# A hybrid attention and state-space encoder layer: the state products on four 64x64 array positions, four powers of C, and a negated row minimum in the softmax

### Which function is being tuned?

```python
proj = x @ w_in
q, k, v, u, g_att, g_ssm = split(proj)
def _s5_scan(u, ..., reverse):           # per group and direction
    lam_bar = exp(lam * dt); b_bar = ((lam_bar - 1) / lam)[..., None] * b
    bu = einsum("blgc,gpc->blgp", u, b_bar)
    states = scan of s[t] = lam_bar * s[t-1] + bu[t]     # backwards if reverse
    return einsum(states.real, c_re) - einsum(states.imag, c_im)
y_s = gelu(y_f + y_b + s5_d * u)
y_s = y_s * sigmoid(y_s @ w_glu + b_glu)
mix = (g_att * (attention(q, k, v) @ w_na_out) + g_ssm * (y_s @ w_s5_out)) @ w_out
h   = LN(alpha * x + mix)
out = LN(alpha * h + (silu(h @ w_gate) * (h @ w_up)) @ w_down)
```

### Which lines change?

Input products: the two directions now share an input group's rows (64) and write the two halves of a bank's partitions, so that four 64x64 positions are visited in turn where two were. Output products: the four tokens of a block with 16 channels make 64 columns, and position and bank are chosen by group and direction; a call now covers four tokens. The powers of C go from five to four, since the scanned state is now read one block later and the first power is shared; the skip term D is added to the lag matrix with an identity product instead of by VectorE. The output then lies in two banks in another order: ScalarE copies one bank (`cross_y`), VectorE adds the other (`finish`), and the sum goes out to memory and comes back in channel order (`store_y`, `load_y`). Each half of a bank is opened once with `start`. Rows of lambda powers are staged for four powers instead of three, the first of them partly from the sync queue. The softmax takes the minimum of the negated scores, which serves as bias for the exponential directly. The diff, cut to its core:

```diff
-        cp = at("cp", [P, 2, 2, TILES, Q + 1, 32], F32, 138)
+        cp = at("cp", [P, 2, 2, TILES, 2 * Q - 1, GC], F32, 138)
+        y4 = at("y4", [P, 2, 4, NB], F32, 156)
...
+        def y_bank(d):
+
+            return ps[WB][:, T:2 * T] if d else ps[YB][:, 0:T]
...
+                if c == 31:
+                    sp.wait_ge(lam_stored, 128)
+                    for d, j, n in ROWS_N:
+                        row = lam_dram[n - 1, 0, d, 1:2, :, :].rearrange("o q n -> o (q n)")
+                        sp.dma_start(lrow[64 + j:128:Q, d, :, :, :].rearrange("p q r n -> p (q r n)"),
+                                     row.to_broadcast([GC, 512])).then_inc(lrow_first, 16)
...
+            def store_y(f):
+
+                act.wait_ge(fin_step, f + 1)
+                for g in range(2):
+                    act.dma_start(y_dram[f, :, GC * g:GC * g + GC, :],
+                                  y4[64 * g:64 * g + 64, f % 2, :, :].rearrange("p q n -> p (q n)")).then_inc(y_stored, 16)
+
+            def cross_y(f):
+
+                act.wait_ge(y_done, f + 1)
+                if f >= 2:
+                    act.wait_ge(y_stored, 32 * (f - 1))
+                act.activation(y4[:, f % 2, :, :].rearrange("p q n -> p (q n)"), y_bank(1), ACT.Copy).then_inc(y_cross, 1)
+
+            def load_y(f):
+
+                act.wait_ge(y_stored, 32 * f + 32)
+                for q in range(4):
+                    act.dma_start(u[32 * q:32 * q + 32, f, :].rearrange("p (j n) -> p j n", j=Q),
+                                  y_dram[f, :, :, NB * q:NB * q + NB].rearrange("j r n -> r j n")).then_inc(y_loaded, 16)
...
+                        if j == 3:
+                            store_y(f - 1)
                         if j == 4:
                             attn_hi(f - 1)
+                        if j == 7:
+                            load_y(f - 1)
...
+                    if j == 10:
+                        cross_y(f)
...
-                    act.wait_ge(fin_step, KS)
-                    for b in range(2):
-                        uf = u[:, 4 * b:4 * b + 4, :]
-                        act.activation(uf, uf, ACT.Gelu_apprx_tanh).then_inc(gelu_done, 1)
+                    store_y(HEADS - 1)
+                if j in (1, 4):
+                    b = j // 4
+                    act.wait_ge(y_loaded, 256 * b + 256)
+                    uf = u[:, 4 * b:4 * b + 4, :]
+                    act.activation(uf, uf, ACT.Gelu_apprx_tanh).then_inc(gelu_done, 1)
                 if j == 2:
                     loop_copy(HEADS - 1, 5)
-                if j in (2, 3):
-                    b = j - 2
+                if j == 3:
+                    load_y(HEADS - 1)
+                if j in (2, 5):
+                    b = j // 5
                     act.wait_ge(gelu_done, b + 1)
                     act.activation(act8b[:, 4 * b:4 * b + 4, 0, :], u[:, 4 * b:4 * b + 4, :], ACT.Copy).then_inc(ys_hi, 1)
...
-                wide = lambda v: v.rearrange("p (t j n) -> p t j n", j=Q + 1, n=16)
+                wide = lambda v: v.rearrange("p (t j n) -> p t j n", j=Q, n=16)
                 cr, ci = (cn[:, f % 2, i, :, :].rearrange("p t (o n) -> p t o n", o=1)
-                          .to_broadcast([P, TILES, Q + 1, 16]) for i in range(2))
+                          .to_broadcast([P, TILES, Q, 16]) for i in range(2))
                 powers = [lk[:, i, :, TILES * f:TILES * f + TILES].rearrange("p j (t o) -> p t j o", o=1)
-                          .to_broadcast([P, TILES, Q + 1, 16]) for i in range(2)]
+                          .to_broadcast([P, TILES, Q, 16]) for i in range(2)]
...
             def finish(f):
 
-                dve.wait_ge(y_done, 2 * f + 2)
-                dve.scalar_tensor_tensor(out=u[:, f, :], in0=u[:, f, :], scalar=col[:, 72 + f:73 + f], in1=ps[YB][:, 0:T],
-                                         op0=ALU.mult, op1=ALU.add).then_inc(fin_step, 1)
+                y = y4[:, f % 2, :, :].rearrange("p q n -> p (q n)")
+                dve.wait_ge(y_cross, f + 1)
+                dve.tensor_tensor(y, y_bank(0), y, ALU.add).then_inc(fin_step, 1)
...
-                dve.scalar_tensor_tensor(out=S[:, :, 0:BAND], in0=ps[AB][:, 0:TT * BAND].rearrange("p (t n) -> p t n", t=TT), scalar=SCALE,
-                                         in1=bm[:, f % 2, :, :], op0=ALU.mult, op1=ALU.add).then_inc(soft_step, 1)
-                dve.wait_ge(soft_step, 3 * f + 1)
-                dve.tensor_reduce(sm[:, 0, :], S[:, :, 0:BAND], AX.X, ALU.max).then_inc(soft_step, 1)
-                dve.wait_ge(soft_step, 3 * f + 2)
-                dve.tensor_scalar(sm[:, 1, :], sm[:, 0, :], -1.0, None, ALU.mult).then_inc(soft_step, 1)
+                dve.scalar_tensor_tensor(out=S[:, :, 0:BAND], in0=ps[AB][:, 0:TT * BAND].rearrange("p (t n) -> p t n", t=TT), scalar=-SCALE,
+                                         in1=bm[:, f % 2, :, :], op0=ALU.mult, op1=ALU.subtract).then_inc(soft_step, 1)
+                dve.wait_ge(soft_step, 2 * f + 1)
+                dve.tensor_reduce(sm[:, 0, :], S[:, :, 0:BAND], AX.X, ALU.min).then_inc(soft_step, 1)
...
+                if f == 0:
+                    pe.wait_ge(d_landed, 16)
+                else:
+                    pe.wait_ge(fin_step, f)
                 pe.wait_ge(bs_turned, f + 1)
                 pe.wait_ge(c_spread, 2 * f + 2)
-                for d in range(2):
+                for g in range(2):
                     for r in range(2):
                         for q in range(4):
-                            c = cp[:, f % 2, r, 4 * d + q, 0:Q, :]
-                            mm = pe.matmul(ps[WB][32 * q:32 * q + 32, (0 if d else 96):(128 if d else 224)], bs[:, r, 4 * d + q, :],
-                                           c[:, ::-1, :] if d else c, start=d == 0 and r == 0, stop=d == 1 and r == 1,
-                                           skip_group_check=True)
+                            pe.matmul(ps[WB][32 * q:32 * q + 32, 0:7 * GC], bs[:, r, 4 * g + q, :], cp[:, f % 2, r, 4 * g + q, :, :],
+                                      start=g == 0 and r == 0, stop=False, skip_group_check=True)
+                for q in range(4):
+                    mm = pe.matmul(ps[WB][32 * q:32 * q + 32, 3 * GC:4 * GC], ident[:, 32 * q:32 * q + 32], dmat[:, f, :],
+                                   start=False, stop=True, skip_group_check=True)
...
-                for first in range(2):
-                    for n in range(8):
-                        q, r = n // 2, n % 2
-                        o = r * 4 * NB + q * NB
-                        for d in range(2):
-                            g = slice(64, 128) if first != d else slice(0, 64)
-                            ut = u4[g, f % 2, q, ::-1] if d else u4[g, f % 2, q, :]
-                            mm = pe.matmul(ps[VB + d][g, o:o + NB], wb[g, r, 4 * d + q, :], ut, start=True, stop=True)
-                            if first == 1 and n == 7:
-                                mm.then_inc(v_ready, 1)
-
-            def s5_out(f, d):
-
-                if d == 0:
-                    pe.wait_ge(tb_staged, 64 * f + 64)
-                    if f > 0:
-                        pe.wait_ge(fin_step, f)
-                    else:
-                        pe.wait_ge(uv_copied, 12)
-                    for j in range(Q):
-                        for q in range(4):
-                            pe.matmul(ps[YB][32 * q:32 * q + 32, j * NB:j * NB + NB], tb[:, q, j, :], u4[:, f % 2, q, :],
-                                      start=j == 0, stop=False, skip_group_check=True)
-                pe.wait_ge(s_ready, 2 * f + d + 1)
-                for j in range(Q):
+                for n in range(8):
+                    q, r = n // 2, n % 2
+                    o = r * 4 * NB + q * NB
+                    for g, d in ((0, 0), (1, 1), (0, 1), (1, 0)):
+                        h = slice(64 * g, 64 * g + 64)
+                        ut = u4[h, f % 2, q, ::-1] if d else u4[h, f % 2, q, :]
+                        mm = pe.matmul(ps[VB + g][64 * d:64 * d + 64, o:o + NB], wb[h, r, 4 * d + q, :], ut, start=True, stop=True)
+                        if n == 7 and d != g:
+                            mm.then_inc(v_ready, 1)
+
+            def s5_out(f):
+
+                pe.wait_ge(tb_staged, 64 * f + 64)
+                if f > 0:
+                    pe.wait_ge(fin_step, f)
+                else:
+                    pe.wait_ge(uv_copied, 12)
+                    pe.wait_ge(zeroed, 3)
+                for q in range(4):
+                    for g in range(2):
+                        h = slice(64 * g, 64 * g + 64)
+                        pe.matmul(y_bank(g)[h, q * NB:q * NB + NB], tb[h, q, :, :].rearrange("p j n -> p (j n)"), u4[h, f % 2, q, :],
+                                  start=q == 0, stop=False, skip_group_check=True)
+                pe.wait_ge(s_ready, 2 * f + 2)
+                for q in range(4):
                     for r in range(2):
-                        for q in range(4):
```

(133 more changed lines are left out.)

33 lines of the change are left out of this document (17 added, 16 removed).

### What does the profiler show before the change?

The page is one execution under the profiler, slowest core; times in us unless marked ns, Lnnn a source line. Parts: engine busy times, 40 slices in busy tenths (PEclk is TensorE's granted clock), DMA queues, the critical chain, the costliest instruction groups (busy, mean ns, idle before and its releaser), DMA issues.

```text
span 1383.3 us, 23743 instructions
## 1 busy us (share of the span) xinstructions
PE 1368.6 (99%) x9106; PEld 1178.1 (85%) x9106; DVE 960.8 (69%) x1300; ACT 677.1 (49%) x978; POOL 131.5 (10%) x190
## 2 busy tenths in 40 slices
PE   8999999999999999999999999999999999999998
PEld 7887888888888888887888888888888888888886
DVE  7989999999985698567666665555555564545454
ACT  5453555555456765345544444444444443333332
POOL 2851111110000000000222220000000000000001
PEclk9999999999999999999999999999999999999999
DMA  9676766666655686664666666666766666666663
GB/s 325 206 242 218 228 212 195 210 190 203 185 164 169 189 303 196 194 197 124 189 190 184 193 185 187 191 185 189 228 186 190 186 188 195 196 193 190 195 198 122
DMA packets 93554, 273.45 MB, mean 198 GB/s; under 512 B 15682, under 2 KB 26306, under 8 KB 93092
## 3 DMA queue, kind: packets, MB, share of 16 engines
q1 hardware_dynamic: 86388, 265.12, 62.3%
q10 hardware_dynamic: 3824, 3.90, 0.8%
q0 software_dynamic: 3264, 3.35, 0.8%
HBM read 267.01 MB, written 5.31 MB: 197 GB/s over the span
## 4 chain that ended last, share of the span: by engine, by line
PE 90%; DVE 4%; POOL 3%; DMA 1%; issue 1%; SPq 0%; ACT 0%; DVEq 0%; ACTq 0%; POOLq 0%
PE bank L1606 41%; PE bank L1609 21%; PE bank L1621 7%; PE bank L1623 7%; PE bank L1622 7%; POOL sq_t L464 1%; DVE wlo L971 1%; PE bank L1739 1%; PE bank L1717 1%; DMA raw<-wstream 1%; PE bank L1697 1%; POOL base L464 0%; DVE scratch L997 0%; DMA lrow<-lam_dram 0%; PE bank L1640 0%
## 5 line engine op out<-in xcount | busy, mean ns | idle before, releaser
L971 DVE TENSOR_TENSOR wlo<-raw,whi 128x1024 fp32r<-128x1024 f32 x463 | 578.7, 1252 | 190.3 <-ACT whi L560 184.3
L560 ACT ACTIVATE whi<-raw 128x1024 fp32r<-128x1024 f32 x463 | 486.7, 1055 | 234.9 <-PE bank L1623 192.7
L1606 PE MATMUL bank<-act,whi 128*128 128x512 f32 x2304 | 582.2, 394 | 6.0 <-DVE act L975 4.1
L1606 PEld LDWEIGHTS bank<-act,whi 128*128 128x128 f32 x2304 | 413.6, 189 | 84.3 <-DVE act L975 5.2
L1609 PEld LDWEIGHTS bank<-act,wlo 128*128 128x128 f32 x2304 | 314.2, 190 | 24.5 <-DVE wlo L971 2.0
L1609 PE MATMUL bank<-act,wlo 128*128 128x256 f32 x2304 | 321.3, 282 | 1.5 <-DVE wlo L971 1.5
L1621 PE MATMUL bank<-whi,mid 128*128 128x512 f32 x340 | 132.3, 389 | 0.0
L1622 PE MATMUL bank<-wlo,mid 128*128 128x512 f32 x340 | 132.3, 389 | 0.0
L1623 PE MATMUL bank<-whi,mid 128*128 128x512 f32 x340 | 132.3, 389 | 0.0
L1526 DVE TENSOR_TENSOR usum<-bank,usum 128x256 f32<-128x256 f32 x44 | 18.7, 425 | 91.5 <-ACT usum L859 91.5
L859 ACT ACTIVATE usum<-bank 128x256 f32<-128x256 f32 x44 | 16.9, 384 | 126.9 <-PE bank L1609 126.9
(11 more groups left out here) (190 smaller groups left out, 1179.7 us busy)
## 6 DMA issues: line engine op xcount, KB each, us to landing
raw<-wstream SPq DMA_DIRECT2D x463, 512.0 KB, 3.7
bt<-b_rows SPq DMA_DIRECT2D x8, 512.0 KB, 5.8
lrow<-lam_dram POOLq DMA_DIRECT2D x96, 32.0 KB, 4.0
lnrow<-lnrows SPq DMA_DIRECT2D x3, 1024.0 KB, 6.3
xraw<-xT SPq DMA_DIRECT2D x8, 256.0 KB, 5.6
bs<-b_states SPq DMA_DIRECT2D x8, 256.0 KB, 4.7
tb<-lag_dram SPq DMA_DIRECT2D x32, 64.0 KB, 3.1
hp<-xtok SPq DMA_DIRECT2D x4, 512.0 KB, 4.6
```

What stands on the lines that cost most here:

```text
L560: act.activation(whi[:, c % HIS, :], raw[:, c % RING, :], ACT.Copy).then_inc(hi_ready, 1)
L971: dve.tensor_tensor(wlo[:, c % RING, :], raw[:, c % RING, :], whi[:, c % HIS, :].bitcast(F32), ALU.subtract).then_inc(lo_ready, 1)
L1606: pe.matmul(bank[:, :], whi[:, sh, i * P:(i + 1) * P], both, start=start and i == 0, stop=stop and i == kn - 1)
```

### How fast was the old version?

| | before |
|---|---|
| median of 3 runs | 1385.35 us (1385.18 to 1387.76) |
| profiled execution, its own time | 1385.07 us |
| its span | 1383.3 us |
| matrix engine busy | 1368.6 us, 99% of the span |
| its weight loads busy | 1178.1 us, 85% |
| VectorE busy | 960.8 us, 69% |
| ScalarE busy | 677.1 us, 49% |
| share of the matrix engine in the chain that ended last | 90% |
| DMA | 273.45 MB, mean 198 GB/s |

### Faster or slower?

Change in run time: -1.1%.

The changed kernel takes 1371.45 us (median of 4 runs, 1370.25 to 1371.58) against 1386.55 us of the kernel before in the same comparison (1385.18 to 1387.91): ratio 0.9889, 95% interval 0.9872 to 0.9906. Two of the four runs of the kernel before lie near 1385.3 us and two near 1387.8, so that their median lies between two groups; from the lower one the distance is 13.8 us, close to that of the spans. The profiled execution itself took 1371.58 us.

The account below looks back on a forecast made before the run. The matrix engine, busy all 41.01 us of a head, was taken as the bound. Savings of 1.97 us a head, 15.8 us in eight, less some 2 us of waits, gave 1371.5 us, range 1367 to 1382.

Parts of the forecast that it names:

- The sum: State layer, whole loop: 1.97 us less a head, 15.8 us in eight, some 2 us given back, 1371.5 us.
- The price of 14.6 ns a record: State products on four array positions: each record takes 14.6 ns, from 128 old output records in 1.87 us.
- inputs save 0.92 us instead of 1.07: Input products: 64 records spread over four positions take 0.94 us a head instead of 2.01, 1.07 less.
- outputs 0.79 instead of 0.90: Output products: 16 records on two positions and 64 on four take 1.44 us a head, 0.90 less.
- The lag blocks save 0.06 us: Lag blocks: 112 columns instead of 128 (0.89 us) plus 8 short records (0.12 us), so no change from 1.02 us.
- about 2 us of waits among the in-order engines: Whole kernel: some 2 us of the saving given back in waits of the in-order engines.
- below 39 us, but tightly: VectorE in each head: four powers for five and no negation keep it below 39 us, but tightly.
- the 3.24 us in which VectorE did not work: VectorE, busy 37.77 us of a 41.01 us head: 3.24 us to spare before it becomes the limit.
- The trip of y through memory: Output y: has a head's time to land; the last may stall ScalarE for a microsecond, covered by the weight ring.
- The strongest way to the other side: State products: 64-column weight loads may pass one at a time, giving about 1389 us; slower had chance 0.08.
- the old 31 ns: Input products before the change: 64 records on two array positions in 2.01 us, 31 ns each.

### Why was the prediction right?

**The main cause: the state products got shorter on the engine that was busy all the time.** Input products fell from 2.01 to 1.09 us a round, output products from 2.34 to 1.55, lag blocks from 1.02 to 0.96. That is 1.77 us, and a round fell by 1.75 us, from 41.01 to 39.26. With nothing changed but the order, so that two array positions took turns instead of four, input products went back to 1.84 us (the kernel took 1375.9 us) and output products to 2.31 us (1376.88 us). The records of such products come in turns, one on each position in use, and a turn of 64x64 products takes 58 ns whether two or four positions share it. The inputs are as many records as before and gain because four share a turn; the outputs already had four positions, and gain because half as many records, at the same price, still have them. The Trainium skill, "TensorEngine Tiling (Array Packing)", section "Tiling Modes", says that different tiles can load weights and multiply in parallel; the trace agrees, with 58.3 ns a turn for two records and for four.

**The sum.** The prediction took 1.97 us a round, 15.8 us in eight, gave back 2 us and named 1371.5 us; the kernel takes 1371.45. So close a hit is luck: the terms were near but not exact, and their errors cancelled, while the runs of the kernel before alone lie 2.7 us apart. The price of 14.6 ns a record was the mean of a run of 128 records with 32 weight columns. In the middle of the new products four records do start every 58.3 ns, 14.6 each, but the 64 records of the inputs also have a beginning and an end of 0.16 us (the first turn takes 107 ns, and the next kind of product starts 148 ns after the last record), so that they come to 17.0 ns each. The outputs have such ends too (16.6 ns over their last 62 records). So inputs save 0.92 us instead of 1.07 and outputs 0.79 instead of 0.90. The lag blocks save 0.06 us where nothing was expected. Eight times 1.77 us are 14.2 us, against 13.5 us that the profiled spans differ by.

**What is given back lies elsewhere than forecast.** The prediction expected about 2 us of waits among the in-order engines. In steady rounds of the changed kernel there are none to speak of (0.5 us of the weight loads for VectorE, once in six rounds). What is lost is lost before the loop: VectorE waits 6.9 us instead of 3.9 for the rows of lambda powers, the matrix engine stands 1.1 us for VectorE, and the first input products start 1.53 us late (the lag blocks ahead of them were already 0.44 us late, 93.83 against 93.39). The first round makes up more than that: the second input products start 0.91 us early.

**VectorE "below 39 us, but tightly".** Its work did stay below, at 36.84 us of a round of 39.26. But the prediction took the 3.24 us in which VectorE did not work for time to spare, and they were not: VectorE's own round, with the waits in it, was 40.57 us in the kernel before, 0.44 us under the matrix engine's 41.01, and is 39.15 in the changed one, 0.1 us under 39.26. The change took just enough from VectorE, and the prediction had no term that says so. With two multiplications (0.79 us) added on VectorE, VectorE's round and the kernel's became 39.90 us and the time 1377.03 us; in six rounds the weight loads waited 3.3 us for its low parts, where they waited 0.5 us without that work. In the kernel before, the same relief without the shorter products changed nothing (ratio 1.0001, 0.9992 to 1.001). So the shorter products are the source of the gain, and the relief lets it arrive. How much of it would be lost without the relief is not measured; by the 40.57 us, an estimate, about 1.3 of the 1.75 us a round.

**The trip of y through memory.** The prediction let it stall ScalarE for a microsecond, covered by the buffered weights. It stalled ScalarE for 2.42 us, and the matrix engine showed no wait there.

**The strongest way to the other side** was that loads of 64 columns pass one at a time, so that four positions run at the old 31 ns. They do not: a record takes 17.0 ns, since the loads of four positions share a turn. The Trainium skill, "TensorE: Matmul & The Clock Gate", section "LDWEIGHTS (loading the stationary operand)", gives columns / 1.2 in ns, an estimate of 53 ns for 64 columns and 27 ns for 32. The trace agrees with the slope, since the mean record of such a load is 135 ns at 64 columns and 107 ns at 32. Its 53 ns are also near the 58.3 ns of a turn, which stayed when half the moving columns were left out; that the load sets the turn is not shown, because no run shortened both lengths at once.

### What carries over to other kernels?

Price small products by turns: one record on each array position in use, 58 ns a turn for 64x64 products on two positions or four, and more where the moving columns are longer (109 ns at 128). Order the calls so that neighbours sit on as many different positions as there are, and read turn, beginning and end apart from the start times of single records. When the leading engine is shortened, check the second one by the length of its own round, from an instruction to the same one a round later, and not by its busy time: 3.24 us without work were 0.44 us to spare. A relief that is worth nothing today may decide how much of the next change arrives, so test both alone and together. And look at the waits of the weight loads too: they showed about 0.55 us a round where the products of the matrix engine showed no wait.

### What did the runs show of the hardware that was not expected?

- On 64x64 positions a turn takes 58.3 ns whether two or four positions share it. Halving only the moving columns left it at 58.3 ns, halving only the weight columns gave 55.8. The Trainium skill, "TensorEngine Tiling (Array Packing)", section "Performance Considerations", says that a product with few columns takes as long as one with about 60; the half-moving run agrees, but with 32 weight columns 16 moving columns took 28 to 29 ns a turn and 64 took 55.8, so there the measurement decides.
- Where an order passes from one pair of positions to the other, turns with records of all four appear by themselves: three in each lot of 64 records. They are why two positions in turn took 31.4 ns a record in the kernel before and 28.8 ns in the changed one with its order undone.
- With two multiplications added, VectorE set the pace at 37.5 us of work in a round of 39.9 us; the rest of its round was 2.4 us without work, of which 1.5 and 0.7 us were waits for ScalarE that came in every round. The matrix engine meanwhile still read 39.77 us busy.
